# Starting a layer's and a feed-forward part's matmuls on inputs without the norm's roots

**Trace summary.** The page is one execution under the profiler, slowest core; times in us unless marked ns, Lnnn a source line. Parts: engine busy times, 40 slices in busy tenths (PEclk is TensorE's granted clock), DMA queues, the critical chain, the costliest instruction groups (busy, mean ns, idle before and its releaser), DMA issues. The chain is left out here.

```text
span 3632.3 us, 46782 instructions
## 1 busy us (share of the span) xinstructions
PE 3393.8 (93%) x17624; PEld 2624.6 (72%) x17624; DVE 1904.2 (52%) x4059; ACT 781.4 (22%) x1602; POOL 328.5 (9%) x440
## 2 busy tenths in 40 slices
PE   6999898989879998999989998999898899989999
PEld 5876756655558887888868676565555688878887
DVE  4714634557445555555566155245663455555555
ACT  2313322146300001000033233321562000010000
POOL 0000011024510000000000000200345000000000
PEclk8999998989989999999989999989899999999999
DMA  4121183220542331222132212812206422322131
GB/s 153 38 84 48 55 241 105 78 108 1 181 133 93 93 93 47 93 81 99 41 108 71 74 50 90 226 65 79 102 1 205 144 81 73 108 72 74 67 113 41
DMA packets 217821, 337.07 MB, mean 93 GB/s; under 512 B 56486, under 2 KB 116626, under 8 KB 212858
## 3 DMA queue, kind: packets, MB, share of 16 engines
q1 hardware_dynamic: 198010, 276.27, 23.6%
q0 software_dynamic: 10176, 48.77, 4.0%
q10 hardware_dynamic: 9408, 8.98, 0.8%
HBM read 313.63 MB, written 37.10 MB: 97 GB/s over the span
## 5 line engine op out<-in xcount | busy, mean ns | idle before, releaser
L377 PE MATMUL pair<-hT,ring 128*128 128x260 f32 (+1 forms) x2112 | 484.2, 391 | 7.8 <-ACT obT L1194 5.9
L377 PEld LDWEIGHTS pair<-hT,ring 128*128 128x128 f32 (+1 forms) x2112 | 408.3, 194 | 77.6 <-issue 8.3
L560 DVE TENSOR_TENSOR arena<-arena,pair 128x260 f32<-128x260 f32 x490 | 188.8, 422 | 397.8 <-PE pair L492 396.7
L492 PE MATMUL pair<-oaT,arena 128*128 128x260 f32 x1248 | 298.3, 382 | 0.0
L392 PE MATMUL pair<-ring,hT 128*128 128x512 f32 x640 | 278.7, 593 | 1.0 <-PEq L1444 1.0
L492 PE MATMUL pair<-hT,ring 128*128 128x260 f32 x1088 | 259.6, 393 | 6.7 <-DVE hT L718 3.8
L492 PEld LDWEIGHTS pair<-oaT,arena 128*128 128x128 f32 x1248 | 237.1, 190 | 36.4
L492 PE MATMUL pair<-hT,arena 128*128 128x260 f32 x1088 | 260.8, 383 | 1.2 <-DVE hT L521 1.2
L492 PEld LDWEIGHTS pair<-hT,ring 128*128 128x128 f32 x1088 | 212.5, 196 | 42.2 <-issue 5.2
L492 PEld LDWEIGHTS pair<-hT,arena 128*128 128x128 f32 x1088 | 206.6, 190 | 33.6 <-issue 2.0
L392 PEld LDWEIGHTS pair<-ring,hT 128*128 128x128 f32 x640 | 120.3, 190 | 146.2 <-issue 145.8
(11 more groups left out here) (421 smaller groups left out, 5017.5 us busy)
## 6 DMA issues: line engine op xcount, KB each, us to landing
ring<-in_w_in_dram SPq DMA_DIRECT2D x38, 2048.0 KB, 8.3
ring<-in_w_ffn_gate_dram SPq DMA_DIRECT2D x10, 2048.0 KB, 7.8
ring<-in_w_ffn_up_dram SPq DMA_DIRECT2D x10, 2048.0 KB, 7.8
ring<-in_w_ffn_down_dram SPq DMA_DIRECT2D x8, 2048.0 KB, 7.9
out_s_win_kv_dram<-in_cache_win_kv_dram SPq DMA_DIRECT2D x2, 8176.0 KB
ring<-in_state_gla_dram SPq DMA_DIRECT2D x8, 1024.0 KB
out_s_gla_dram<-ring SPq DMA_DIRECT2D x16, 512.0 KB, 3.0
ring<-in_w_in_dram SPq DMA_DIRECT2D x64, 128.0 KB, 3.3
```

The source lines that it names most:

```text
L377: last = pe.matmul(pair[o][0:m, half, 0:HA], lhs(k), rhs[:, k, half * HA:(half + 1) * HA], start=(k == 0), stop=(k == nk - 1))
L492: last = pe.matmul(step_bank(q, prod), a[:, k, :], b[:, k, :], start=(k == 0), stop=(k == kh - 1))
L560: dve.tensor_tensor(dst, a, step_bank(q, prod), op).then_inc(sem("st_sums"), 1)
```

**Starting point.**

| what | value |
|---|---|
| time, median of 3 (lowest to highest) | 3641.92 us (3641.07 to 3644.6) |
| the profiled execution's own time; its span | 3634.31 us; 3632.3 us |
| PE busy, share of the span | 3393.8 us, 93% |
| DVE; ACT; POOL busy | 1904.2 us, 52%; 781.4 us, 22%; 328.5 us, 9% |
| mean granted clock of PE, of full speed | 0.957 |
| slabs of w_in, 2048 KB each, issue to landing (median) | 8.3 us |
| first block: x_sample's DMA issued; first transposes start | 8.38 us; 21.43 us |
| first block: lines L640, four transposes to 128 columns, first three and later ones | 1.12, 1.11, 1.11 us; 0.66 us |
| parameters turned in layer 0's opening (L801, L803) | 0.41 and 1.06 us |
| one block product (8 matmuls of L492) in steady steps, start to start | 1.75 us |
| DVE, one sum over 128x1040 (L519) | 1.24 us |
| DVE, reciprocal over 128x520 in the opening (L955) | 3.40 us |
| POOL, TENSOR_SCALAR on 128x128 and three other forms (L2280), mean | 0.614 us |

**Task.**

```python
def layer_forward(x, lw, nsa_fn, conv_buf, h0, s0):
    h = rms_norm(x, lw['norm_mix'])
    (rg_y, rg_x, g_q, ...) = split_cols(h @ lw['w_in'])
    xc, conv_new = causal_conv(rg_x, conv_buf, ...)
    hr, h_last = rglru(xc, h0, ...)        # u = sqrt(-expm1(2 log_a)) * (inp * xc)
    o_a = jax.nn.gelu(rg_y) * hr
    ...
    merged = m_a * (o_a @ lw['w_rg_out']) + m_b * (o_b @ lw['w_gla_out']) + m_c * (o_c @ lw['w_nsa_out'])
    x = x + merged @ lw['w_out']
    h = rms_norm(x, lw['norm_ffn'])
    x = x + (jax.nn.silu(h @ lw['w_ffn_gate']) * (h @ lw['w_ffn_up'])) @ lw['w_ffn_down']
```

**Change tried.** The first slab of each layer is loaded ahead: that of layer 0 in the first block, behind x, whose DMAs now come first, and that of layer 1 at the end of the feed-forward part of layer 0. The norm of the opening is split: GpSimd multiplies x by the gain into `ocT` (six of the eight tiles already in the first block, or in the feed-forward part of the layer before), and four of the eight squares are made there as well. The projections rgx 0 and rgx 1 run on `ocT` without roots; between them TensorE does the sums and the roots, and the roots are multiplied into their outputs and, for all later projections, into `ocT` to give `hT`. The parameters are turned after rgx 1. In the feed-forward part the gain is multiplied into `hT` by GpSimd, tile by tile, and the gate and up steps run on that; the roots (`FROOTS`) are multiplied into the outputs of all 11 gate and 11 up steps by VectorE. The norm's matmuls stand inside the first gate step. Merging and the feed-forward part become one block. The loop over the two layers is written out. In the gates of the opening a square on ScalarE takes the place of a reciprocal and an addition on VectorE.

```diff
+    def load_first(eng, l, done):
+
+        t, r0, rt, c0, w = SLABS[FIRST]
+        src = A[t][l][r0 * P:(r0 + rt) * P, c0:c0 + w]
+        eng.dma_start(slab_view(FIRST), src.rearrange("(k p) n -> p k n", p=P)).then_inc(done, 16)
...
+                if made and half == 0 and made[1] + k > 0:
+                    pe.wait_ge(*made[0](made[1] + k))
...
+            if between and half == 0:
+                between()
...
+    def with_gain(eng, l, k):
+        return eng.tensor_scalar(ocT[:, k, :], xT[:, k, :], par[:, MIXG + KT * l + k:MIXG + KT * l + k + 1], None, ALU.mult)
...
+            got = sem("x_in")
+            sp.dma_start(con[:, 0:P], C["con"][:, 0:P]).then_inc(got, 16)
+            sp.dma_start(gain_rows[0:L * KT, :], A["norm_mix_g"].rearrange("l (a n) -> (l a) n", n=P)).then_inc(got, 16)
+            sp.dma_start(xr[0:NB, NT, :], A["x_sample"][:, 0, :]).then_inc(got, 16)
+            for half in range(2):
+                cs = slice(half * 512, half * 512 + 512)
+                sp.dma_start(xr[:, 0:NT, cs], A["x_prompt"][0][:, cs].rearrange("(t p) n -> p t n", p=P)
+                             ).then_inc((got, sem("win_moved"))[half], 16)
+            load_first(sp, 0, sem("io_moved"))
+            sp.dma_start(con[:, P:], C["con"][:, P:]).then_inc(sem("io_moved"), 16)
...
+            sp.wait_ge(sem("io_moved"), 64)
...
+        @block.scalar
+        def _(act):
+            for k in range(EARLY_SQ):
+                act.wait_ge(sem("io_copied"), k + 2)
+                act.activation(hT[:, k, :], xT[:, k, :], ACT.Square).then_inc(sem("io_sq"), 1)
+
+        @block.gpsimd
+        def _(pool):
+            for k in range(EARLY_XG):
+                pool.wait_ge(sem("io_copied"), k + 2)
+                with_gain(pool, 0, k)
...
+            for k in range(1, EARLY_SQ):
+                dve.wait_ge(sem("io_sq"), k + 1)
+                own(dve.tensor_tensor(hT[:, 0, :], hT[:, 0, :], hT[:, k, :], ALU.add))
+            dve.wait_ge(sem("io_moved"), 64)
...
-    with nc.Fori(0, L) as l:
+    for l in range(L):
...
+                            if nm == "rgx" and n == 0:
+                                proj_T(pe, (nm, n), column, ocT, made=(lambda n_: since_start("io_sq", n_), 1 - EARLY_XG))
+                                norm_pe(pe, "mix", ms0)
+                            elif nm == "rgx" and n == 1:
+                                proj_T(pe, (nm, n), column, ocT, between=lambda: spread_roots_pe(pe, "mix"))
+                                turn_parameters()
+                            else:
+                                proj_T(pe, (nm, n), column, hT, made=(lambda n_: normed("mix", "h", n_), 1) if nm == "rgx" and n == 2 else None)
+                            if nm == "rgx" and n >= 3:
+                                gates(n - 3)
+                            if nm == "rgy" and n < 3:
+                                gates(5 + n)
...
+            @block.gpsimd
+            def _(pool):
+                for k in range(EARLY_XG, KT):
+                    with_gain(pool, l, k).then_inc(sem("io_sq"), 1)
+
             @block.scalar
             def _(act):
                 own = Own(act, sem("act_own"), own_counts["act"])
+                for k in range(EARLY_SQ, KT):
+                    act.activation(hT[:, k, :], xT[:, k, :], ACT.Square).then_inc(sem("norm_sq"), 1)
...
+                for k in range(EARLY_SQ, KT):
+                    dve.wait_ge(sem("norm_sq"), k - EARLY_SQ + 1)
+                    last = dve.tensor_tensor(ms0, ms0, hT[:, k, :], ALU.add)
+                    if k < KT - 1:
+                        own(last)
+                last.then_inc(sem("norm_sum"), 1)
+                for i in range(2):
+                    own(dve.memset(XP[i][:, 0:3], 0.0))
                 norm_mean(dve, own, "mix")
-                dve.wait_ge(sem("par_turned"), 1)
-                dve.tensor_copy(par[:, 0:NPR], bank[7][:, 0:NPR]).then_inc(sem("par_set"), 1)
-                dve.wait_ge(sem("par_set"), 1)
+                norm_roots(dve, own, "mix")
+                dve.wait_ge(*normed("mix", "sum", 3))
+                own(dve.tensor_copy(ROOTS, pair[2].rearrange("p a n -> p (a n)")[:, 0:TA]))
+
+                def evac_rooted(n):
+                    wait_proj(dve, ("rgx", n))
+                    dve.tensor_tensor(two(XP[n][:, 3:3 + TA]), both(proj_pair(("rgx", n))), two(ROOTS), ALU.mult
+                                      ).then_inc(sem("proj_read_act"), 1)
+
+                evac_rooted(0)
+                for k in range(KT):
+                    dve.tensor_tensor(hT[:, k, :], ocT[:, k, :], ROOTS, ALU.mult).then_inc(sem("norm_h"), 1)
+                evac_rooted(1)
...
-                    act.activation(AC[:, n, :], TR[n % 2], ACT.Exp, scale=pk[:, 6, n:n + 1],
-                                   bias=pk[:, 6, n:n + 1]).then_inc(sem("rg_a"), 1)
+                    own(act.activation(AC[:, n, :], TR[n % 2], ACT.Exp, scale=pk[:, 6, n:n + 1],
+                                       bias=pk[:, 6, n:n + 1]))
+                    act.activation(TR[n % 2], AC[:, n, :], ACT.Square).then_inc(sem("rg_a"), 1)
...
-                    own(dve.tensor_scalar(TX[n % 2], DN[n % 2], 1.0, None, ALU.add))
-                    own(dve.reciprocal(TX[n % 2], TX[n % 2]))
-                    dve.scalar_tensor_tensor(VB[:, n, :], DN[n % 2], 2.0, TX[n % 2], ALU.mult,
+                    dve.scalar_tensor_tensor(VB[:, n, :], TR[n % 2], 1.0, DN[n % 2], ALU.add,
                                              ALU.mult).then_inc(sem("rg_v"), 1)
 
...
+                loads_of_phase(sp, 5, l)
+                if l + 1 < L:
+                    slot_sem, landed = slab_ready(names[-NSLOT])
+                    sp.wait_ge(*slab_used(names[-NSLOT]))
+                    load_first(sp, l + 1, slot_sem)
+                    sp.wait_ge(slot_sem, landed + 16)
...
-                norm_pe(pe, "ffn", ms8)
+                for q in range(N_FFN, len(STEPS)):
+                    n, *k = STEPS[q]
+                    open_slab(pe, step_slab(q))
+                    if q == N_FFN:
+                        product(pe, q, "P1", wsum, inputs, made="ffn")
+                        product(pe, q, "P2", wsum, inputs, made="ffn", made_from=KT // 2)
+                        product(pe, q, "P5", wsum, inputs)
+                        norm_pe(pe, "ffn", ms8)
+                        for prod in ORDER[3:]:
+                            product(pe, q, prod, wsum, inputs)
+                        pe.wait_ge(sem("st_kept"), q + 1)
+                        spread_roots_pe(pe, "ffn")
+                        continue
...
+                        if k[0] == 0:
+                            norm_root(act, "ffn")
+                            act.wait_ge(*normed("ffn", "sum", ADDED_UP["ffn"] + 2))
+                            act.activation(FROOTS[:, 0:T], ROOT_BANK["ffn"][0], ACT.Copy)
+                            act.activation(FROOTS[:, T:TA], ROOT_BANK["ffn"][1], ACT.Copy).then_inc(sem("norm_rt"), 1)
+                        act.wait_ge(sem("merged"), 9 + k[0])
+                        act.activation(GATE, GATE, ACT.Silu).then_inc(sem("proj_read_act"), 1)
...
+                        if q == NTH["fd", 1, 0, 1] and l + 1 < L:
+                            act.wait_ge(*sums_done(NTH["fd", 0, 16, 1], "C21"))
+                            for k_ in range(EARLY_SQ):
+                                act.activation(hT[:, k_, :], xT[:, k_, :], ACT.Square).then_inc(sem("norm_sq"), 1)
...
+                def last_squares():
+                    for k in range(KT - 2, KT):
+                        add_square(dve, "ffn", k, ms8)
+
+                own = Own(dve, sem("dve_own"), own_counts["dve"])
+                dve.wait_ge(*normed("ffn", "h", KT))
+                input_sums(dve, "hf", inputs, last_squares)
...
+                        if k[0] == 0:
+                            dve.wait_ge(*normed("ffn", "rt", 3))
+                        dve.tensor_tensor(GATE, GATE, rep(FROOTS, 2), ALU.mult).then_inc(sem("merged"), 1)
...
+                        own(dve.tensor_tensor(up, up, rep(FROOTS, 2), ALU.mult))
...
+            @block.gpsimd
+            def _(pool):
+                for k in range(KT):
+                    if k % 2 == 0:
+                        pool.wait_ge(*sums_done(N_WO + k // 2, "C21"))
+                    pool.tensor_scalar(hT[:, k, :], xT[:, k, :], par[:, PR["ffn"] + k:PR["ffn"] + k + 1], None, ALU.mult
+                                       ).then_inc(sem("norm_h"), 1)
+                if l + 1 < L:
+                    wait_proj(pool, ("fd", 1, 8, 1))
+                    for k in range(EARLY_XG):
+                        if k in (0, 4):
+                            pool.wait_ge(*sums_done(NTH["fd", k // 4, 16, 1 - k // 4], "C21"))
+                        with_gain(pool, l + 1, k)
```

More of the change, by code:

```diff
@@ L53 @@
 NPR = 88
+MIXG = NPR
 CC, _at = {}, 0
@@ L288, in slab_ready @@
         i = names.index(name)
```

(106 more changed lines are left out.)

109 lines of the change are left out of this document (52 added, 57 removed).

**Effect.** Change in run time: -1.7%.

The changed kernel takes 3578.39 us (median of 4 runs, 3577.84 to 3587.21), the kernel before 3642.09 in the same rounds: a ratio of 0.983 (95% interval 0.9813 to 0.9847), 64 us. The forecast was 3604 us with a range of 3592 to 3616; the kernel gained 64 us instead of 38.

A forecast was written before the change was run, and what follows sets the result against it. The prediction took TensorE to bound the kernel, at 93% of the span. Gains of 9 us in layer 0's opening, 11 in layer 1's and 18 in the feed-forward openings sum to 38 us: 3604 us, range 3592 to 3616.

The forecast's parts named there:

- the first block's end: Layer 0's opening: the block before the first projection, now also carrying the 2 MB slab, still ends at 30 us.
- the norm's matmuls: Layer openings: sums (1.99 us), spreading of roots (2.59) and turning of parameters (1.5) move into TensorE's stream, 6.1 us.
- the wait at the start: Layer 0's opening: waiting for GpSimd's last two tiles and a slow clock after idling costs 3 to 4 us.
- Layer 0's opening: Start of layer 0: the first projection can start once the first block is over; gain about 9 us.
- Layer 1's opening: Start of layer 1: 18 us from block start to first projection, less 6.1 and 1.5, plus a little; gain 11 us.
- a little: Layer 1's opening: small unpriced gain from the loop and the block border that go, within the 11 us.
- Feed-forward: Each layer, w_out's last product to the second step: 28.7 us before; gain 9 us, 18 in both layers.
- The waits of 2 to 3 us: Feed-forward opening: TensorE still waits some 2 to 3 us for the tiles and for T1.
- the 1.75 us per block product: Feed-forward opening: seven products of 1.75 us each, with the sums and the roots, need 16.9 us.
- The added multiplies: Gate and up steps: 1.24 us more on VectorE in each of 44; rival: 55 us delay, 3659 us; slower 0.03.
- the reciprocals taken off VectorE: Opening: VectorE loses the reciprocals, 3.40 us each, which does not move the end.
- four groups of slow transposes: Layer 0's opening: first four groups at 21 us took 1.1 us, later ones 0.66; cited for the slow clock.

**Why the prediction was wrong in its size.**

The forecast was a gain of 38 us, 9 and 11 in the two layer openings and 18 in the two feed-forward openings; the kernel gained 64. The direction and the places were right: TensorE bounds the kernel, and nearly all of the gain that the traces show lies at the four places where TensorE had to wait for a norm. The step that failed is the pricing of the layer openings: the forecast carried the old trace's times over to the new order (the first block's end, the norm's matmuls, the wait at the start) and made them worth 20 us, where the runs show 37 to 42.

The main cause of the outcome is these openings: the first projection no longer waits for the norm's roots, nor for its slab (the 2 MB of weights). It starts at 24.4 us instead of 48.8 in layer 0, and 2.9 us after layer 0's last product instead of 23.8 in layer 1. That is 37 us net of 47 in one pair of traces, and 42 of 57 in a second pair, whose trace of the kernel before is of an execution near the median. Two kernels show that both halves are needed: with the slab fetched in the opening instead of ahead of it the changed kernel took 3609.3 us, 29 to 31 more, and with only the roots put back ahead of the first projection 3597.0 us, 16.6 more.

- **Layer 0's opening, forecast 9 us, measured 20 to 25.** The mechanism was right and four terms were off. The first block's end, after which the projections can start, was estimated at 30 us, as before, since it now also carries a 2 MB slab. It ended at 24.1 and the first projection started at 24.4 (5.6 us): x comes first, and its transposes start at 7.4 us instead of 21.4 and run under the other loads. The norm's and the parameters' matmuls were carried over at the 6.1 us that they took before; but there they ran in idle stretches at a granted clock of 0.50, that is 1.2 GHz. Inside the stream of projections the sums, the roots and the parameters take 1.00, 1.30 and 0.78 us from start to start (3.0 us less). The wait for GpSimd and for the clock was put at 3.5 us; the first projection takes 8.6 us, where a steady one takes 7.1, so it was 1.5 (2.0 less). And the kernel before lost 1.6 us more in its first three projections (22.8 us for 21.2, at a granted clock of 0.59 at first), which was not counted. The forecast's 9.2 and these 12.2 give 21.4. By the first gate matmuls, which now stand one projection later, the traces have 71.61 - (57.45 - 7.07) = 21.2.
- **Layer 1's opening, forecast 11 us, measured 17 to 18.** The same: 3.0 us for the norm's matmuls at full clock, 1.9 for the first three projections of before (23.1 us), and some 2 for the border between the layers, which was forecast as "a little". With only the loop written out, the wait at the border fell from 16.3 to 11.3 us.
- **Feed-forward, forecast 18 us in both layers.** The waits of 2 to 3 us were forecast rightly (0.85 and 1.94), but in the profiled execution the clock fell to 1.2 GHz after them, so that the first steps of the two layers (from w_out's last product to the second gate or up step) together gained 11.9 us. What failed there is the 1.75 us per block product, which holds at 2.4 GHz only. Where the clock stayed high the first step took 18.0 us instead of 28.7, 21 us in both layers: so it was with the waits filled by useless matmuls, and so it was unfilled, after the same two waits, in layer 0 of the kernel with the slab fetched late and of the one with the roots put back. In the medians the norm's new order is worth 13 to 15 us: with only the old feed-forward norm put back, in the joined block, the kernel took 3593.7 us. That kernel still keeps a part of the gain: it waits 1.17 us for the roots, where the kernel before waits 3.55. That the median did not gain from the filling (3579.5 us) speaks for executions in which the clock does not fall, but no trace of a typical execution of the changed kernel shows it, so this part stays an inference.
- **The added multiplies, feared at 55 us** if they delayed every step, move nothing: in layer 1 TensorE takes 245.6 us with them from the second gate or up step to the last one, 20 steps, and 245.5 without. The forecast that the reciprocals taken off VectorE in the opening don't move the end either is borne out only by argument, from TensorE's rows without a gap there; it was not tried alone.
- **The sum.** The openings were forecast at 20 us and gave 37 to 42. The second pair of traces adds 12.5 from the stages with the feed-forward parts and 2.5 from the middle, 57 in all; the changed kernel's executions outside the profile are 5 to 9 us shorter than the profiled ones, which is about what two slow first steps cost. What stays open: writing out the loop alone, with nothing else of the change, brought 11.9 us by the medians, where the forecast put "a little" on it; 5.0 of them are seen at the border, and the rest is spread thinly over the layers without a row that shows why.
- **Two slips that carry nothing.** The forecast read four groups of slow transposes (1.1 us) where the trace has three, and put the products, the sums and the roots of a first step at 16.9 us, where they add to 16.8.

After the same waits of 0.85 and 1.94 us the next block product, P5, took 3.19 to 3.81 us in six profiled layers and 1.99 in two, at a granted clock of 0.50 to 0.53 over the products behind the waits in the six and 1.00 in the two. The Trainium skill (TensorE: Matmul & The Clock Gate, Part 1) names an idle and a busy state of TensorE's clock, 1.2 and 2.4 GHz, and says that the moment at which it rises varies from run to run. The traces agree on the two levels; how far the moment varies, no run here shows.

**What to carry to other kernels.**

When work on the critical path moves from an idle stretch into a busy stream of matmuls, price it at the busy stream's clock, not at the duration that the old trace shows: here the same matmuls took 1.07 and 1.37 instead of 1.99 and 2.60 us. Ask of every late start which releases end close together: here the norm's roots and the first slab would each have held the first projection, and putting either back cost 17 and 30 us, so both had to be moved. And before a difference of 10 us in 3600 is explained from one trace per kernel, profile each kernel twice.

**What the runs showed of the hardware that was not expected.**

- Waits of 0.85 and 1.94 us in an otherwise full stream were followed by some 9 to 10 us at half speed (granted clock 0.50 to 0.53 over these stretches) in six profiled layers, and by full clock (1.00) in two.
- GpSimd's multiplication of a 128x520 f32 tile by a column took 1.59 us in the median (1.58 to 1.97) for the openings' gain, and 2.03 us (1.58 to 2.49) during the w_out steps. VectorE was busy beside both, 7.6 of 11 us in the first block and 23.8 of 37 us in the w_out steps, so that its being busy does not by itself set the longer time.
- A 2 MB slab of w_in landed 8.5 us after its issue in the median of a whole run, but with three issued together in the opening (in the kernel that fetched the first one there) the median was 14.4 us.
